# Two of eight experts with 64 slots instead of 96, chosen on chip by token count

## What was changed

VectorE ranks experts 1 to 7 by their token counts. Expert 0 stays at position 0; the two with the fewest tokens go to positions 1 and 7 of 0 to 7 and are given 64 slots, that is, two token tiles; the others keep three. The expert numbers are written to a small tensor, and SyncE reads seven of them into registers and takes each weight load's row from them. The flag is now set if a position's count passes its own limit. Only position 0 is collected by matmuls, positions 1 to 7 by indirect DMAs, one expert fewer in advance than before. The last expert's output leaves PSUM in one copy of 128 partitions. The scratch for dynamic DMAs is set to 8192.

```diff
-GATHERS = ((0, 2), (2, 5), (5, 8))
+GATHERS = ((0, 1), (1, 4), (4, 8))
+SMALL = (1, 7)
+SMALL_CAP = 64
...
+        def tiles(n, g):
+            return (0, 2) if n == 0 and g // 2 in SMALL else (0, 1, 2)
...
+            def read_experts():
+                for p in range(1, E):
+                    expert[p] = sp.value_load(chosen_expert[0:1, p:p + 1], min_val=1, max_val=E - 1)
+
+            def chosen_rows(src, p, i, n):
+                at = sp.snap(expert[p] * n + i, min_val=n, max_val=E * n - 1)
+                return src[bass.ds(at, 1)].rearrange("u p n -> (u p) n")
+
             def load_u(n, u):
-                sp.dma_start(w13[(UNITS * n + u) % USLOTS], u13[u].rearrange("p (w q n) -> p w q n", w=2, q=4)).then_inc(in_u[(UNITS * n + u) % USLOTS], 16)
+                p, i = divmod(u, 2 * KD)
+                src = chosen_rows(u13, p, i, 2 * KD) if p else u13[u]
+                sp.dma_start(w13[(UNITS * n + u) % USLOTS], src.rearrange("p (w q n) -> p w q n", w=2, q=4)).then_inc(in_u[(UNITS * n + u) % USLOTS], 16)
...
             over = sp.value_load(flag[0:1, 0:1], min_val=0, max_val=1)
+            read_experts()
             first_refills()
...
                 if n == 0 and g == 0:
-                    pe.wait_ge(flag_done, 1)
+                    pe.wait_ge(count_out, 1)
...
-                    for t in range(3):
+                    for t in tiles(n, g):
...
-                for turn in range(3):
+                for turn in range(2 if n == 0 and e in SMALL else 3):
...
+            step(V.tensor_copy(old4[:, 2, :], ps[:, 4, 0:8]), count_out)
+            step(V.scalar_tensor_tensor(key, old4[:, 2, :], float(E), con(FIRST_KEY, n=E), ALU.mult, ALU.add))
+            step(V.tensor_tensor(less, across(key), key.unsqueeze(2).broadcast_to([P, E, E]), ALU.is_lt))
+            step(V.reduce_sum(rank, less, AX.X))
+            step(V.tensor_tensor(perm, across(rank), con(RANKS, n=E).unsqueeze(2).broadcast_to([P, E, E]), ALU.is_equal))
+            V.tensor_tensor(less, perm.rearrange("p a e -> p e a"), across(iota8), ALU.mult)
+            for a in range(4):
+                ins = V.tensor_tensor(moved[:, a], perm, across(old4[:, a, :]), ALU.mult)
+            step(ins)
+            V.reduce_sum(place, less, AX.X)
+            step(V.reduce_sum(new4, moved, AX.X))
+            V.tensor_copy(chosen_expert[0:1, :], new4[0:1, 3, :])
+            step(V.tensor_tensor(new4[:, 2, :], new4[:, 2, :], con(CAPS, n=E), ALU.subtract))
+            step(V.reduce_max(rt[:, 6, 2:3], new4[:, 2, :], AX.X))
+            step(V.tensor_scalar(rt[:, 6, 3:4], rt[:, 6, 2:3], 0.0, None, ALU.is_gt))
             V.tensor_copy(flag[0:1, 0:1], rt[0:1, 6, 3:4]).then_inc(flag_done, 1)
...
-    nc = bacc.Bacc("TRN2", target_bir_lowering=False, num_devices=1)
+    nc = bacc.Bacc("TRN2", target_bir_lowering=False, num_devices=1, dynamic_dma_scratch_size=8192)
```

More of the change, by code:

```diff
@@ L40 @@
 DSLOTS = 7
-GATHERS = ((0, 2), (2, 5), (5, 8))
+GATHERS = ((0, 1), (1, 4), (4, 8))
+SMALL = (1, 7)
+SMALL_CAP = 64
+ORDER = [7] + [SMALL.index(p) if p in SMALL else len(SMALL) + [q for q in range(1, E) if q not in SMALL].index(p) for p in range(1, E)]
 VECS = {}
@@ L58 @@
 TOK, QUARTER, SIDE, EVEN, ODD, SPARE6, SPARE7 = [PICK + 32 + i for i in (0, 2, 3, 4, 5, 6, 7)]
-NCONST = PICK + 40
+RANKS, FIRST_KEY, SHORT, CAPS = [PICK + 40 + E * i for i in range(4)]
+ROWS_LAST = PICK + 40 + 4 * E
+NCONST = ROWS_LAST + P
 YROWS = 2 * T + 1 + P // 4 + P // 2
@@ L75, in constants @@
     c[:, ROWS:ROWS + P] = np.concatenate([np.arange(32), np.arange(64, 96), np.arange(32, 64), np.arange(32, 64)])
+    c[:, ROWS_LAST:ROWS_LAST + P] = np.concatenate([np.arange(32), np.arange(64, 96), np.arange(32), np.arange(64, 96)])
+    c[:, RANKS:RANKS + E] = ORDER
+    c[:, FIRST_KEY:FIRST_KEY + E] = [100000.0] + list(range(1, E))
+    c[:, SHORT:SHORT + E] = [32.0 * (p in SMALL) for p in range(E)]
+    c[:, CAPS:CAPS + E] = [SMALL_CAP if p in SMALL else SLOTS for p in range(E)]
     c[:, MEANS + 8] = 1.0 / D
@@ L284, in hybrid_rglru_rwkv7_mlstm_moe @@
         gidx = sb("gidx", [P, 24], U32)
+        chosen_expert = sb("chosen_expert", [1, E], I32)
+        srt = hidT[:, :, :, :].rearrange("p b t n -> p (b t n)")
+        old4, new4 = [srt[:, i:i + 32].rearrange("p (a e) -> p a e", a=4) for i in (0, 32)]
+        key, rank, place = [srt[:, i:i + 8] for i in (64, 72, 80)]
+        less, perm = [srt[:, i:i + 64].rearrange("p (a e) -> p a e", a=8) for i in (96, 160)]
+        moved = srt[:, 256:512].rearrange("p (a b e) -> p a b e", a=4, b=8)
+        chosen = srt[:, 512:544].rearrange("p (c k e) -> p c k e", c=CH, k=2)
         sidx = idx
@@ L338, in hybrid_rglru_rwkv7_mlstm_moe @@
         wrt_done, parts_out, ms_out = sem("wrt_done"), sem("parts_out"), sem("ms_out")
-        lg_done, tk_done, tk_out, rt_exp_in, rt_exp, sel_done, pos_done, pos_out, slots_done, flag_done = [sem(n) for n in
-            ("lg_done", "tk_done", "tk_out", "rt_exp_in", "rt_exp", "sel_done", "pos_done", "pos_out", "slots_done", "flag_done")]
+        lg_done, tk_done, tk_out, rt_exp_in, rt_exp, sel_done, pos_done, count_out, slots_done, flag_done = [sem(n) for n in
+            ("lg_done", "tk_done", "tk_out", "rt_exp_in", "rt_exp", "sel_done", "pos_done", "count_out", "slots_done", "flag_done")]
         count_done = sem("count_done")
@@ L362, in sgs, with hids, yts, gins @@
             return 0 if n == 0 else 4 * n - 3
+        def tiles(n, g):
+            return (0, 2) if n == 0 and g // 2 in SMALL else (0, 1, 2)
+        def hids(n, g):
+            return sum(len(tiles(m, i)) for m in range(n) for i in range(STAGES)) + sum(len(tiles(n, i)) for i in range(g))
+        def yts(n):
+            return 0 if n == 0 else (E + 1) * n - 1
+        def gins(e):
+            return sum(16 * len(tiles(0, 2 * i)) for i in range(1, e + 1))
+        def sents(e):
+            return sum(16 if i in SMALL else 32 for i in range(e))
         SQ = {"mix0": 0, "ffn0": 1, "mix1": 2, "ffn1": 3, "final": 4}
@@ L455, in _ @@
             u2 = A["moe2"].rearrange("(u p) n -> u p n", p=P)
+            expert = {}
+            def read_experts():
[4 more added lines that the diff above has]
+                return src[bass.ds(at, 1)].rearrange("u p n -> (u p) n")
             def load_u(n, u):
-                sp.dma_start(w13[(UNITS * n + u) % USLOTS], u13[u].rearrange("p (w q n) -> p w q n", w=2, q=4)).then_inc(in_u[(UNITS * n + u) % USLOTS], 16)
+                p, i = divmod(u, 2 * KD)
+                src = chosen_rows(u13, p, i, 2 * KD) if p else u13[u]
+                sp.dma_start(w13[(UNITS * n + u) % USLOTS], src.rearrange("p (w q n) -> p w q n", w=2, q=4)).then_inc(in_u[(UNITS * n + u) % USLOTS], 16)
             def load_d(n, v):
-                sp.dma_start(w2t[(TILES * n + v) % DSLOTS], u2[v]).then_inc(in_d[(TILES * n + v) % DSLOTS], 16)
+                p, i = divmod(v, 2 * NB)
+                src = chosen_rows(u2, p, i, 2 * NB) if p else u2[v]
+                sp.dma_start(w2t[(TILES * n + v) % DSLOTS], src).then_inc(in_d[(TILES * n + v) % DSLOTS], 16)
             def refill_unit(n, u):
@@ L569, in gather @@
             def gather(e):
-                if e > 2:
-                    pool.wait_ge(xg_done, XG0 + e - 2)
-                for b in range(3):
+                if e > 1:
+                    pool.wait_ge(xg_done, XG0 + e - 1)
+                for b in tiles(0, 2 * e):
                     nc.gpsimd.indirect_dma_start(landed[:, T * b:T * (b + 1)], None, x_rows.rearrange("r (i n) -> (r i) n", i=4),
@@ L580, in _ @@
             pool.wait_ge(ix_done, IX0 + 1)
-            for e in range(2, 4):
+            for e in range(1, 3):
                 gather(e)
@@ L586, in _ @@
                                              ye[:, 0:512], None).then_inc(y_sent, 16)
[L587 to L591, removed]
+                if e not in SMALL:
+                    nc.gpsimd.indirect_dma_start(y_rows.rearrange("r (h n) -> (r h) n", h=4), bass.IndirectOffsetOnAxis(ap=sidx[:, 1, e:e + 1], axis=0),
+                                                 ye[:, 512:768], None).then_inc(y_sent, 16)
+                if e + 3 < E:
+                    gather(e + 3)
+            pool.wait_ge(y_sent, sents(E - 1))
             for a in range(2):
@@ L1051, in gather_first @@
                     for c in range(CH):
-                        ins = mm(ps[:, 6 + j % 2, (k % 2) * 2 * SLOTS:(k % 2 + 1) * 2 * SLOTS],
-                                 xtok[:, c, k * P:(k + 1) * P], OH[:, c, 0:2, :].rearrange("p e s -> p (e s)"), c == 0, c == 1)
+                        ins = mm(ps[:, 6 + j % 2, (k % 2) * SLOTS:(k % 2 + 1) * SLOTS],
+                                 xtok[:, c, k * P:(k + 1) * P], OH[:, c, 0, :], c == 0, c == 1)
                 ins.then_inc(m_gather, 1)
@@ L1105, in scatter @@
             def scatter(n, e, c):
+                if n == 0:
+                    if c == 0:
+                        pe.wait_ge(m_hid, hids(0, STAGES))
```

(110 more changed lines are left out.)

## What the kernel has to compute

```python
def moe_swiglu(xn, w_router, w1, w3, w2):          # T = 256 tokens, 8 experts
    logits = xt @ w_router
    top_logit, top_idx = lax.top_k(logits, 2)
    gates = jax.nn.softmax(top_logit, axis=-1)
    ...                                            # tokens sorted into blocks by expert
    def expert_block(args):
        xb, e = args
        return (jax.nn.silu(xb @ w1[e]) * (xb @ w3[e])) @ w2[e]
    ...                                            # gated sum of each token's two rows
```

## The kernel as it stood

| what | value |
|---|---|
| time, median of 3 (lowest to highest) | 1242.67 us (1240.94 to 1245.65) |
| span of the profiled execution | 1240.2 us |
| TensorE busy, mean granted clock | 1219.8 us (98%), 0.991 |
| VectorE, ScalarE, GpSimd busy | 285.8, 165.0, 53.4 us |
| bytes moved by DMA | 359.52 MB, mean 290 GB/s |
| SyncE waiting for TensorE before a unit load (line 458) | 414.5 us in 119 waits |
| SyncE waiting for TensorE before a down-tile load (line 461) | 206.2 us in 85 waits |
| VectorE's flag (line 1928), first refill of a unit by SyncE | 537.6 us, 543.95 us |
| first `up` matmul | 540.13 us |

### Profiler output for the unedited kernel

One profiled execution on the slowest core, in us unless ns is written; L12 is line 12 of the kernel. 1 busy time (PEld: TensorE's weight loads), 2 busy tenths in 40 slices (PEclk: granted clock), 3 DMA queues, 4 the chain that ended last, 5 costly groups with the idle time before them and its releaser, 6 DMA issues.

```text
span 1240.2 us, 27160 instructions
## 1 busy us (share of the span) xinstructions
PE 1219.8 (98%) x12707; PEld 1036.7 (84%) x12707; DVE 285.8 (23%) x634; ACT 165.0 (13%) x346; POOL 53.4 (4%) x58
## 2 busy tenths in 40 slices
PE   7999999999999999999999999999999999999997
PEld 6889888888888889854488889888888888898884
DVE  5748344000000484332101100110111011001104
ACT  4416211000000135241000000000000000000001
POOL 0012000100000000001000000000000000000000
PEclk9999899999999999999999999999999999999999
DMA  9600095564100735479999999999999999999955
GB/s 347 262 1 3 3 370 189 173 235 170 51 1 17 316 136 221 187 291 382 407 420 419 410 419 418 412 416 421 415 415 415 416 416 414 412 419 411 389 190 189
DMA packets 78088, 359.52 MB, mean 290 GB/s; under 512 B 6568, under 2 KB 16304, under 8 KB 61328
## 3 DMA queue, kind: packets, MB, share of 16 engines
q1 hardware_dynamic: 74288, 347.18, 70.3%
q0 software_dynamic: 3232, 10.36, 2.2%
q10 hardware_dynamic: 448, 0.17, 0.1%
HBM read 350.72 MB, written 6.96 MB: 288 GB/s over the span
## 4 chain that ended last, share of the span: by engine, by line
PE 98%; DVE 1%; DMA 0%; ACT 0%; issue 0%; DVEq 0%; SPq 0%
PE ps L599 97%; DMA W<-in_l_w_in 0%; PE ps L661 0%; DVE xn L2063 0%; PE ps L989 0%; ACT S L1514 0%; DVE W L1715 0%; DVE S L1907 0%; ACT S L1297 0%; PE ps L1025 0%; DVE xn L1991 0%; DVE W L1996 0%; DVEq L102 0%; ACT S L1352 0%; SPq L402 0%
## 5 line engine op out<-in xcount | busy, mean ns | idle before, releaser
L599 PE MATMUL ps<-W,S 128*32 128x352 f32 (+3 forms) x9008 | 701.0, 468 | 1.1 <-DVE W L1996 0.9
L599 PEld LDWEIGHTS ps<-W,S 128*32 128x32 f32 (+1 forms) x9008 | 584.6, 111 | 115.1 <-issue 42.7
L599 PE MATMUL ps<-xn,W 128*128 128x256 f32 (+1 forms) x1392 | 307.7, 380 | 0.0
L599 PEld LDWEIGHTS ps<-xn,W 128*128 128x128 f32 (+1 forms) x1392 | 263.1, 190 | 39.9 <-issue 3.3
L2006 DVE TENSOR_TENSOR S<-S,ps 128x352 f32<-128x352 f32 x48 | 25.0, 521 | 582.5 <-ACT S L1458 578.8
L599 PE MATMUL ps<-S,W 128*128 128x256 f32 (+2 forms) x648 | 140.7, 375 | 6.7 <-DMA W<-in_l_w_in 6.7
L599 PEld LDWEIGHTS ps<-S,W 128*128 128x128 f32 (+2 forms) x648 | 117.3, 192 | 23.2 <-issue 7.7
L1458 ACT ACTIVATE S<-ps 128x352 f32<-128x352 f32 x48 | 20.5, 462 | 597.0 <-PE ps L599 593.2
L599 PE MATMUL ps<-W 64*64 64x64 f32 (+1 forms) x1296 | 52.0, 229 | 1.7 <-DVE W L1715 1.5
L1777 DVE TENSOR_TENSOR S<-S,ps 128x256 f32<-128x256 f32 x20 | 8.4, 421 | 194.6 <-ACT S L1368 194.6
L599 PEld LDWEIGHTS ps<-W 64*64 64x64 f32 (+1 forms) x1296 | 49.2, 142 | 3.4 <-DVE W L1715 2.1
(11 more groups left out here) (277 smaller groups left out, 400.8 us busy)
## 6 DMA issues: line engine op xcount, KB each, us to landing
W<-in_moe SPq DMA_DIRECT2D x128, 1408.0 KB
W<-in_moe SPq DMA_DIRECT2D x176, 512.0 KB
W<-in_l_ffn_w SPq DMA_DIRECT2D x12, 2048.0 KB
W<-in_l_ffn_w SPq DMA_DIRECT2D x6, 1536.0 KB
W<-in_l_w_in SPq DMA_DIRECT2D x4, 2048.0 KB
W<-in_l_w_out SPq DMA_DIRECT2D x2, 4096.0 KB, 20.2
W<-in_l_w_in SPq DMA_DIRECT2D x2, 4096.0 KB, 15.2
W<-in_l_w_in SPq DMA_DIRECT2D x2, 1024.0 KB
```

Source lines behind the costliest of these rows:

```text
L599: return nc.tensor.matmul(o, l, r, start=start, stop=stop, **kw)
```

## Timing with the edit

New time over old: 0.983, so faster.

The changed kernel took 1221.43 us (median of 4, 1218.73 to 1222.21), the kernel before 1242.51 us (median of 4, 1240.94 to 1245.65). The ratio is 0.983, 95% interval 0.9817 to 0.9842: some 21 us faster. The profiled span went from 1240.2 to 1219.9 us, 20.3 us.

A forecast was written before the change was run, and what follows sets the result against it. Once TensorE used up its lead, the DMA, full at 415 GB/s, was to set the time: 21.6, some 3 and about 1 us won, less 2 us, about 24 us in sum, giving 1218 us, range 1206 to 1229.

The forecast's parts named there:

- The limit changes hands: Expert phase: TensorE uses up its lead at position 1, then waits for weights, so the full DMA sets the time.
- the 56 us: Expert phase: TensorE streaming taken away by the change, 28 us from each of two experts; the forecast gain is far under it.
- The end of the phase fills up: From 1170 to 1220 us: 11.8 MB moved in 50 us would take 28.4 us at 415 GB/s, 21.6 less.
- 3 us more behind the last tile: After the last down tile: TensorE needs only a pair of two turns, so some 3 us more are won.
- Later refills: Ahead of the flag: the longer VectorE chain and seven register reads hold back the first refills by an estimated 2 us.
- A slightly higher rate: Expert phase: the DMA, always full, may move a little more than 415 GB/s; the 1206 us end of the range.
- the low end: Whole kernel: 1206 us, holding if the always full DMA moves a little more than 415 GB/s.
- A shorter closing part: End of the kernel: shorter last copies win about 1 us.
- The feared cost of the registers: SyncE: 2.6 us for each of 266 chosen loads would end the kernel at about 1256 us; chance of slower 0.05.
- the 24.6 counted there: End of the expert phase: 21.6 us of unused DMA time plus some 3 us after TensorE's last tile.

## Review

### Why the prediction was nearly right

The forecast was 1218 us in a range of 1206 to 1229; the change took 1221.43 us against 1242.51.

**The limit changes hands: right, and it is the main cause of the outcome.** The change takes one token tile of three, a third of TensorE's streaming, from two of eight experts but loads the same 277 MB of weights. The prediction held that TensorE's demand for weights, 410 GB/s, lay so close to what the DMA was already moving, 415 GB/s, that most of the 56 us could not come out. In the trace after, TensorE waits 25.3 us for weight loads where it waited for none, for the most part at a DMA share of 1.01 to 1.02 and 417 to 420 GB/s. Runs on the chip show it as the cause: with a quarter of the weight bytes left out of nearly all loads the changed kernel took 1183.97 us, the full 57 us below the kernel before; with the same bytes left out the old kernel took 1242.30 us against 1241.29, the same. And the gain doesn't follow TensorE's work: one small expert gave 1220.86 us, two 1221.43, three 1217.50.

The Trainium skill (HBM Reference, "Specifications (TRN2)") says that a core that streams alone gets about 425 GB/s, bounded by its 16 DMA engines. The trace comes within 2% of that: from 600 to 1160 us it ran at 418 GB/s, with a share of 1.02.

**The end of the phase fills up: right in kind, over-sized.** The prediction took the unused DMA time of the last 50 us, 21.6 us, as won in full, and 3 us more behind the last tile. By the bytes, the stretch from 1160 us to the last down matmul had 26.2 us of unused time before and still has 11.6 us now; 14.6 us were won. The step left out that TensorE still sets the pace there. The last unit is issued at 1151.5 us; of the weights only down tiles are left after it, and they wait for their ring of 7 slots. From 1171 to 1191 us TensorE, without a gap, frees the slots of a pair every 6.45 us (loads issued at 1171.1, 1177.6, 1184.0 and 1190.5 us), where it took 9.68 us before (1181.5, 1191.2, 1200.9 and 1210.5 us). A pair is 1.05 MB, so these loads ask for 163 GB/s, before for 108. The small last expert makes the end shorter, but doesn't fill it. The chain of waits of the kernel after shows the last steps (start us, length us, what):

```profile
1160.85 31.18 PE ps L648 x360
1192.05 0.05 SPq L507
1192.20 6.25 DMA W<-in_moe
...
1198.49 1.83 PE ps L648 x8
1200.34 0.05 SPq L507
1200.49 6.44 DMA W<-in_moe
...
1206.98 1.11 PE ps L648 x8
```

After 31.2 us of matmuls, TensorE twice releases a slot, and the tile that goes into it lands 6.25 and 6.44 us later, after TensorE has begun to wait for it. In these two stretches it stands still for only 2.0 and 1.2 us; the rest it spends on tiles already there. The DMA moved 301 and 291 GB/s in them, below its full rate. Whether a deeper ring or another order of the loads would win this time was not tried.

**Later refills: the delay came, but the window behind it still moved more.** The longer sort and the seven register reads were to cost 2 us. The flag did come later (540.7 us for 537.6) and so did the first refill (545.97 for 543.95), but from 540 to 600 us the DMA moved more than before, 377 against 360 GB/s, worth 2.3 us. (Some 0.6 us of this is only a shift, as the loads ahead of the flag were issued at 530.7 us for 530.1.) The delay itself was paid: from 544 to 548 us the DMA moved 0.5 MB instead of 1.2. From 548 to 560 us it moved 4.7 MB instead of 3.5, more than it had lost: the next refills came earlier than before, the second at 547.99 us for 549.13, the third at 552.74 for 554.32. TensorE frees the first units sooner, as it collects the tokens of one expert by matmuls instead of two: eight collecting matmul records took 1.13 us for 1.57. The prediction had no term for that.

**A slightly higher rate: left to the low end, and it came.** From 600 to 1160 us the DMA moved 234.3 MB against 232.8, worth 3.6 us. The rate is 418 GB/s in the runs in which TensorE waits in this stretch (two and three small experts), and 416 where it doesn't wait before 1140 us (before, and with one small expert); that TensorE's slots held the loads back a little until then fits this, and was not tried by itself.

**A shorter closing part: wrong.** 1 us was expected from shorter copies; from the last down matmul to the end it is 11.9 us after 11.7.

**The feared cost of the registers: absent.** If each load whose row comes from a register had cost SyncE 2.6 us, 1256 us was the price. With three quarters of the bytes the changed kernel, with all of those loads, keeps TensorE without a gap from 600 to 1140 us.

So the forecast's mechanism held, and that its sum came so near is in part luck: the end gave 10 us less than the 24.6 counted there and the closing part 1 us less, while the first window and the higher rate gave 5.9 us where 2 us of cost had been set down.

### What to carry to other kernels

Before work is taken from the engine that is always busy, divide the bytes of a stretch by its busy time and compare with the rate at which the DMA runs full: here the two were 2% apart (410 and 418 GB/s), and of 56 us taken from TensorE 21 came out. An engine without a single wait can still be within a few per cent of a second limit, and then the gain is the slack of that second limit, not the work removed. Half of the change (one small expert, at the end of the phase) gives the whole gain, 1220.86 us against 1221.43; beyond that, fewer bytes are what was seen to help. Filling the last stretch, where 11.6 us of DMA time are unused, was not tried.

### What was not expected of the hardware

How long a load is under way told a full DMA from a nearly full one more clearly here than the DMA share did. In the DMA view between 800 and 1100 us (count, KB each, median us from issue to landing), the changed kernel has

```profile
W<-in_moe SPq DMA_DIRECT2D x56, 1408.0 KB, 17.8
W<-in_moe SPq DMA_DIRECT2D x78, 512.0 KB, 16.8
```

and the kernel before with each weight load cut to three quarters of its bytes

```profile
W<-in_moe SPq DMA_DIRECT2D x56, 1056.0 KB, 7.1
W<-in_moe SPq DMA_DIRECT2D x78, 384.0 KB, 5.6
```

The shares in those stretches were 1.01 to 1.02 and 0.90, and the cut loads are only a quarter smaller. With one small expert, where TensorE does not wait in this stretch and the share is 1.01, the medians were 12.5 and 11.7 us. A tile little more than a third the size of a unit takes nearly as long as the unit: most of that time it stands behind what was issued earlier. The Trainium skill (DMA: Bandwidth & Descriptors, "Queues, rings and completion order") says that an engine takes the descriptors of a ring in their order, and the two medians of the changed kernel, 17.8 and 16.8 us, agree with it.

TensorE's weight-load busy time is no guide here: it was 1036.7 us in the kernel before and 754.6 us in the same kernel with the cut loads, at spans of 1240.2 and 1240.5 us. The cause is open. The Trainium skill (Trainium Kernel Development and Optimization, "Performance Expectations") counts the busy share of these loads among the good measures of the distance to the roofline; here 84% and 61% stand beside the same time, and the measurement decides.
